# First block's index queries left out, blocks normalised in the order 2-3-4-1, side steps moved, rows handled singly

## The edit

The projection of the index queries leaves out block 1 (token rows 0 to 127), with its copy, rotation and transposes. The blocks go through the first normalisation in the order 2, 3, 4, 1 (numbers 1, 2, 3, 0 in the code). One of the three gained scalings of blocks 2 to 4 stays in side step 23, two go to 24. The queries of head 0 move from after row 11 of step 6 to after rows 7 and 11, their key scores from after row 15 to after rows 11 and 15. In step 5 VectorE adds three rows instead of six. GELU runs for each row instead of each pair.

```diff
@@ -60,6 +60,7 @@
 
 TOK_KINDS = ("qi", "kv", "q0", "q1")
 TOK_START = (0, 5, 9, 13)
+FIRST_ORDER = tuple(range(1, NT)) + (0,)
 U_KI = 4
 TURNS = {"qi": 4, "kv": 2, "ki": 1, "q0": 4, "q1": 4}
 TURN0 = {"qi": 0, "kv": 4, "ki": 6, "q0": 7, "q1": 11, "end": 15}
@@ -79,7 +80,7 @@
 G_TURN = G_SCALE + 1
 G_LAST = G_TURN + 1
 I_QUERY = 6
-BY_DVE = ((), (), (), (), (1, 4, 6, 9, 12, 14), (1, 4, 6, 9, 12, 14))
+BY_DVE = ((), (), (), (), (1, 4, 6, 9, 12, 14), (4, 9, 14))
 
 
 def pe_steps(n):
@@ -353,7 +354,7 @@
         block = ctx.enter_context(nc.Block())
         def gelu_groups(i, j):
 
-            return [[2 * j], [2 * j + 1]] if i == ITERS - 1 and j >= 6 else [[2 * j, 2 * j + 1]]
+            return [[2 * j], [2 * j + 1]]
 
         def for_all_iterations(eng, body, enter=None, leave=None):
 
@@ -380,7 +381,7 @@
 
                 sp.dma_start(xn_tok[:, b, :], x[b * P:(b + 1) * P, :]).then_inc(x_in[b], 16)
 
-            fetch_block(0)
+            fetch_block(FIRST_ORDER[0])
             sp.dma_start(cst, consts).then_inc(const_in, 16)
             sp.dma_start(par, params).then_inc(par_in, 16)
 
@@ -400,7 +401,7 @@
             for b in range(NT):
                 fetch(0, b)
                 if b + 1 < NT:
-                    fetch_block(b + 1)
+                    fetch_block(FIRST_ORDER[b + 1])
             for a in range(2):
                 sp.dma_start(qk_gain[:, a, :], rows[D + a * HD:D + (a + 1) * HD].partition_broadcast(P)).then_inc(gain_in, 16)
             sp.dma_start(g2row0, rows[0:D].partition_broadcast(P)).then_inc(g2row_in, 16)
@@ -509,15 +510,16 @@
             pe.wait_ge(const_in, 16)
             def turn_first(b):
 
-                turn_block(xn_tok[:, b, :], b + 1, 2 * b - 2, 4 + 2 * (b % 2), b > 1)
+                turn_block(xn_tok[:, FIRST_ORDER[b], :], b + 1, 2 * b - 2, 4 + 2 * (b % 2), b > 1)
 
             turn_first(0)
 
-            def first_product(q, b):
-
+            def first_product(q, p):
+
+                b = FIRST_ORDER[p]
                 pe.wait_ge(w_ready, q + 1)
                 if q == 0:
-                    pe.wait_ge(x_ready, 2 * b + 2)
+                    pe.wait_ge(x_ready, 2 * p + 2)
                 wh, wl = unit_parts(TOK_START[0] + q, 2)
                 tb = slice(b * P, (b + 1) * P)
                 for c in range(2):
@@ -540,11 +542,10 @@
                 turn_first(2)
                 first_product(3, 0)
                 first_product(2, 1)
+                first_product(3, 1)
                 turn_first(3)
-                first_product(3, 1)
                 for q in range(4):
-                    for b in range(2, NT):
-                        first_product(q, b)
+                    first_product(q, 2)
 
             def token_projection(g):
                 for q in range(4):
@@ -554,8 +555,8 @@
                     for b in range(NT):
                         n = NT * g + b
                         tb = slice(b * P, (b + 1) * P)
-                        if q == 0:
-                            pe.wait_ge(tp_out, n - 3)
+                        if q == 0 and n > NT:
+                            pe.wait_ge(tp_out, n - 4)
                         for c in range(2):
                             k = 2 * q + c
                             ins = split_product(banks[:, b, :], (x_hi[:, k, tb], xn_lo[:, k, tb]),
@@ -571,7 +572,7 @@
                     m = TURN0[kind] + j
                     if m >= 2:
                         pe.wait_ge(tt_out, m - 1)
-                    for b in range(NT):
+                    for b in range(kind == "qi", NT):
                         src = ki_raw[:, b, :] if kind == "ki" else raws[:, TOK_KINDS.index(kind) % 2, b, j * P:(j + 1) * P]
                         ins = pe.transpose(banks[:, 4 + m % 2, b * P:(b + 1) * P], src, ident)
                     ins.then_inc(tt_done, 1)
@@ -583,6 +584,7 @@
                     token_projection(g)
                 if kind == "qi":
                     pe.wait_ge(w_ready, U_KI + 1)
+                    pe.wait_ge(x_ready, 2 * NT)
                     wh, wl = unit_parts(U_KI, KC)
                     for k in range(KC):
                         ins = split_product(banks[:, 6, :], (wh[:, k, :], wl[:, k, :]), (x_hi[:, k, :], xn_lo[:, k, :]),
@@ -626,7 +628,7 @@
                         ins.then_inc(w_used, 1)
 
 
-            pe.wait_ge(tp_out, NT * len(TOK_KINDS))
+            pe.wait_ge(tp_out, NT * len(TOK_KINDS) - 1)
             channel_products(0, 20)
             token_turns("q1")
             channel_products(20, 4)
@@ -813,10 +815,10 @@
                             side(4 * i + q)
                         if i == I_QUERY:
                             for a in range(2):
-                                if q == 2:
+                                if q == 2 + a:
+                                    side_keyscore(r, 0, a)
+                                if q == 1 + a:
                                     side_query(r, 0, a)
-                                if q == 3:
-                                    side_keyscore(r, 0, a)
                         elif I_QUERY < i < I_QUERY + PH:
                             h = i - I_QUERY
                             if q in (1, 2):
@@ -836,12 +838,13 @@
                 full, (hi, lo) = slot_of(u)
                 act.activation(hi, full, ACT.Copy).then_inc(w_split, 1)
 
-            def split_norm(blocks, full):
-
-                for b in blocks:
+            def split_norm(*places):
+
+                for p in places:
+                    b = FIRST_ORDER[p]
                     for j in range(2):
-                        act.wait_ge(n_out, 2 * b + j + (1 if full is xn_block else 2 * NT + 1))
-                        act.activation(x_hi[:, 4 * j:4 * j + 4, b * P:(b + 1) * P], full(b)[:, 4 * j:4 * j + 4, :],
+                        act.wait_ge(n_out, 2 * p + j + 1)
+                        act.activation(x_hi[:, 4 * j:4 * j + 4, b * P:(b + 1) * P], xn_block(b)[:, 4 * j:4 * j + 4, :],
                                        ACT.Copy).then_inc(x_split, 1)
 
             def squares(n, src, col, junk):
@@ -857,24 +860,24 @@
             act.wait_ge(pad_set, 1)
             act.activation(st[:, 4, 15:16], scores[:, ITERS * 2 * NKEY:ITERS * 2 * NKEY + 1], ACT.Sqrt)
             def block_squares(b):
-                act.wait_ge(x_in[b], 16)
-                squares(b, xn_tok[:, b, :], b, square)
+                act.wait_ge(x_in[FIRST_ORDER[b]], 16)
+                squares(b, xn_tok[:, FIRST_ORDER[b], :], b, square)
 
             block_squares(0)
             root(0, 0, 1)
             split_weights(0, 0)
             block_squares(1)
-            split_norm([0], xn_block)
+            split_norm(0)
             root(1, 1, 1)
             split_weights(0, 1)
             block_squares(2)
             split_weights(0, 2)
             split_weights(0, 3)
             block_squares(3)
-            split_norm([1], xn_block)
+            split_norm(1)
             root(2, 2, 1)
             root(3, 3, 1)
-            split_norm([2, 3], xn_block)
+            split_norm(2, 3)
 
             def copy_out(g):
 
@@ -883,15 +886,14 @@
                     root(NT + g - 2, 0, (8, 16)[g - 2])
                 split_weights(0, TOK_START[g] + WSLOTS + 1)
                 split_weights(0, TOK_START[g] + WSLOTS + 2)
-                for b in range(NT):
-                    n = NT * g + b
+                for b in range(g == 0, NT):
                     if b < NT - 1:
-                        act.wait_ge(tp_done, (NT - 1) * g + b + 1)
+                        act.wait_ge(tp_done, (NT - 1) * g + b)
                     else:
                         act.wait_ge(w_used, TOK_START[g] + 4)
                     if b == 0 and g >= 2:
                         act.wait_ge(tt_done, TURN0[TOK_KINDS[g - 2]] + TURNS[TOK_KINDS[g - 2]])
-                    if g == 0 and b == 0:
+                    if g == 0 and b == 1:
                         act.wait_ge(n_sq, NT)
                     if TOK_KINDS[g] == "kv":
                         act.activation(raws[:, g % 2, b, 0:256], banks[:, b, 0:256], ACT.Copy).then_inc(part_out, 1)
@@ -908,7 +910,8 @@
                         act.activation(kiT_low[64:P], banks[64:P, 4 + m % 2, :], ACT.Copy).then_inc(tt_out, 1)
                         continue
                     dst = {"q0": qT[:, j, :], "q1": qT[:, 4 + j, :], "kv": kT[:, j % 2, :], "qi": qiT[:, j, :]}[kind]
-                    act.activation(dst, banks[:, 4 + m % 2, :], ACT.Copy).then_inc(tt_out, 1)
+                    first = P if kind == "qi" else 0
+                    act.activation(dst[:, first:], banks[:, 4 + m % 2, first:], ACT.Copy).then_inc(tt_out, 1)
 
             act.nop(nofuse=True).then_inc(cp_out, 4)
             for g, kind in enumerate(TOK_KINDS):
@@ -1066,7 +1069,7 @@
                     for n_gelu, ks in enumerate(gelu_groups(i, j)):
                         act.wait_ge(dot_done, r * PTOP + (i * PTOP + ks[-1] + 1))
```

(30 more changed lines are left out.)

## What the kernel has to compute

```python
def attend_block(args):                      # one block of 128 queries, t0 = 0, 128, 256, 384
    qb, qib, wib, t0 = args
    tq = t0 + jnp.arange(Q_BLOCK)
    dots = jnp.einsum('bqhd,bsd->bqhs', qib, ki) * IDX_SCALE
    iscore = jnp.einsum('bqh,bqhs->bqs', wib, jax.nn.relu(dots)).astype(jnp.float32)
    iscore = jnp.where((key_pos[None, :] <= tq[:, None])[None], iscore, -jnp.inf)
    _, sel = lax.top_k(iscore, k_sel)        # k_sel = 128
    valid = sel <= tq[None, :, None]
    ...                                      # attention over the selected keys

def reference(...):
    xn = rms_norm(h, norm1_g)
    proj = xn @ w_in                         # conv gates, q, k, v, index queries qi, index keys ki, merge gates
    ...
    h = h + merged @ w_o
    hn = rms_norm(h, norm2_g)
    # per token and each of 8 heads: 2 x 128 key scores, top 16 pairs, experts eidx
    ue = peer_u[eidx]; ve = peer_v[eidx]     # 128 gathered rows per token
    act = jax.nn.gelu(jnp.einsum('td,thkd->thk', xc, ue), approximate=False)
    h = h + jnp.einsum('thk,thkd->td', g * act, ve)
```

## Baseline

| | before |
|---|---|
| median of 3 runs | 1769.39 us (1766.31 to 1770.75) |
| profiled execution's own time / span | 1767.12 / 1765.2 us |
| TensorE matmul busy | 1518.1 us, 86% |
| VectorE busy | 1179.1 us, 67% |
| ScalarE busy | 647.8 us, 37% |
| GpSimd busy | 769.5 us, 44% |
| gathers (software queue) | 536.90 MB, 73.9% of 16 DMA engines' span |
| high part of a weight unit on ScalarE, mean | 1061 ns |
| low part of a weight unit on GpSimd, mean | 2436 ns |
| weight unit, median from issue to landing | 3.4 us |
| mean granted TensorE clock | 0.972 |

### One profiled run, no edit

How to read it: one execution, slowest core, us unless ns; L and a number is a source line. 1 busy time by engine, 2 the same in 40 slices (tenths; PEclk the granted TensorE clock), 3 DMA queues, 4 the chain that set the end, 5 groups by cost and what they waited for, 6 DMA issues and landing times.

```text
span 1765.2 us, 18239 instructions
## 1 busy us (share of the span) xinstructions
PE 1518.1 (86%) x4604; PEld 816.1 (46%) x4604; DVE 1179.1 (67%) x2818; ACT 647.8 (37%) x1794; POOL 769.5 (44%) x572
## 2 busy tenths in 40 slices
PE   7989999989899996899999987777777777778776
PEld 6867888857455443444444442333332323333332
DVE  4369973326788777566666766666677777666666
ACT  4344333313688323333333333333333333333333
POOL 1432444403444433344443444555555545545552
PEclk9999999999999998999999999999999999999999
DMA  4221222278999999989999999999999999999998
GB/s 164 84 72 60 95 95 91 88 296 324 421 411 397 418 411 365 399 342 420 419 419 417 387 415 421 422 421 416 418 423 422 421 421 418 418 392 422 422 422 366
DMA packets 94152, 602.59 MB, mean 341 GB/s; under 512 B 10369, under 2 KB 12801, under 8 KB 28545
## 3 DMA queue, kind: packets, MB, share of 16 engines
q0 software_dynamic: 73728, 536.90, 73.9%
q1 hardware_dynamic: 20352, 64.88, 10.4%
HBM read 599.65 MB, written 2.10 MB: 341 GB/s over the span
## 4 chain that ended last, share of the span: by engine, by line
PE 19%; DMA 17%; DVE 12%; issue 9%; POOL 2%; ACT 2%; DVEq 0%; POOLq 0%; ACTq 0%
DMA arena<-in_uv,eidx 17%; PE banks L804 14%; DVE arena L1519 4%; PE banks L778 4%; POOL arena L1141 2%; ACT ireg L1079 1%; DVE topi L1436 1%; DVE ireg L1437 1%; DVE topi L1443 1%; DVE kiT L1473 1%; DVE ireg L1466 0%; DVE ireg L1470 0%; DVE kiT L1433 0%; DVE kiT L1440 0%; PE banks L787 0%
## 5 line engine op out<-in xcount | busy, mean ns | idle before, releaser
L804 PE MATMUL banks<-arena,ireg 128*128 128x512 f32 x2000 | 946.8, 622 | 217.0 <-ACT ireg L1079 214.8
L1141 POOL DMA_INDIRECT arena<-in_uv,eidx x512 | 638.8, 1248 | 754.0 <-PE banks L804 544.3
L804 PEld LDWEIGHTS banks<-arena,ireg 128*128 128x128 f32 x2000 | 379.1, 197 | 761.0 <-issue 409.6
L1519 DVE CUSTOM_DVE_ANT_0 arena<-arena,tokmaj 128x1024 f32<-128x1024 f32 x384 | 463.9, 1225 | 269.9 <-DMA arena<-in_uv,eidx 266.6
L1068 ACT ACTIVATE kiT<-kiT 128x2 f32<-128x2 f32 (+1 forms) x258 | 52.4, 203 | 766.6 <-DVE kiT L1519 766.3
L1115 POOL TENSOR_TENSOR w_lo<-arena,w_hi 128x1024 fp32r<-128x1024 f32 x53 | 129.1, 2436 | 221.0 <-ACT w_hi L837 221.0
L1519 DVE CUSTOM_DVE_ANT_0 arena<-arena,xn 128x1024 f32<-128x1024 f32 x128 | 154.0, 1224 | 70.3 <-DMA arena<-in_uv,eidx 69.9
L1079 ACT ACTIVATE ireg<-cst,kiT 128x128 f32<-128x128 f32 x500 | 171.7, 387 | 11.0 <-PE banks L804 10.3
L500 PE MATMUL banks<-x_hi,w_hi 128*128 128x512 f32 x328 | 128.7, 392 | 0.0
L502 PE MATMUL banks<-x_hi,w_lo 128*128 128x512 f32 x328 | 127.7, 389 | 0.0
L501 PE MATMUL banks<-xn_lo,w_hi 128*128 128x512 f32 x328 | 127.6, 389 | 0.0
(11 more groups left out here) (175 smaller groups left out, 1289.7 us busy)
## 6 DMA issues: line engine op xcount, KB each, us to landing
arena<-in_w_units SPq DMA_DIRECT2D x105, 512.0 KB, 3.4
arena<-in_uv,eidx POOLq DMA_INDIRECT x512, 11.8
tokmaj<-in_x SPq DMA_DIRECT2D x4, 512.0 KB, 7.0
arena<-in_x SPq DMA_DIRECT2D x1, 1536.0 KB, 11.4
out_h<-arena SPq DMA_DIRECT2D x1, 1536.0 KB, 5.3
vreg<-in_keys_t SPq DMA_DIRECT2D x8, 128.0 KB, 12.2
arena<-in_rows SPq DMA_DIRECT2D x1, 512.0 KB, 9.6
arena<-in_x SPq DMA_DIRECT2D x1, 512.0 KB, 5.3
```

The lines of the kernel that those rows point to most:

```text
L804: ins = pe.matmul(banks[:, 4 + 2 * (blk % 2) + s, :], diag[:, n % DIAGS, :], slots[:, slot(k), D + s * 512:D + (s + 1) * 512], start=(head ...
L1141: pool.indirect_dma_start(slots[:, slot(k), :], None, uv, bass.IndirectOffsetOnAxis(eidx[:, i % 2, k:k + 1], 0)).then_inc(row_in[slot(k)], 16)
L1519: dve.tensor_tensor_reduce(out=slots[:, slot(k), 0:D], in0=slots[:, slot(k), 0:D], in1=token, scale=1.0, scalar=0.0, op0=ALU.mult, op1=ALU ...
```

## Expected

TensorE was taken to set the pace until about 400 us, the gathers afterwards. 1769.4 less 3 us (front) and 4 us (gathers) gave 1762.4; predicted 1762.5 us, range 1755 to 1770.

## Timing with the edit

Faster: a run takes 0.58% less time than it did.

The changed kernel took 1758.86 us (median of 7 runs, 1757.58 to 1762.33) against 1769.39 us before (7 runs, 1764.52 to 1771.16). The ratio is 0.9942 with a 95% interval of 0.9929 to 0.9955, so it is 10.3 us faster by the ratio (10.5 by the medians).

What follows compares the result with a forecast made beforehand.

Steps and rivals of the forecast that it cites:

- The front, 3 us: Index-query projection before about 400 us: 24 matmuls (5.5 us) and four transposes (0.5 us) saved, 2 to 3 us waited, net 3 us.
- The new block order costs nothing: First normalisation: the last block's values should be ready before the index keys want them, so no loss.
- The gathers, 4 us: After about 400 us: 5 and 8 us lost against 420 GB/s around 680 and 760 us; 4 of the 13 regained.
- two queries of 10.32 us split into two places: Gathers around 760 us, 8 us lost: splitting smooths the releases, but the key scores come hardly sooner.
- the loss near 680 us: Gathers at 367 GB/s, 5 us lost to VectorE's scalings and added rows; three rows, 3.6 us, go to TensorE.
- Single rows start half of TensorE's rows about 1.1 us sooner: Gathered rows: GELU for each row lets TensorE start half of its rows about 1.1 us sooner; no separate gain given.
- The extra GELU instructions run on a mostly idle engine: ScalarE during the gathered rows: the added GELU instructions fall on a mostly idle engine; no cost put in the sum.
- The strongest way to the slower side: Before 660 us full TensorE gets three more 1.7 us rows, gathers lose 5 us more, front gives nothing: 1775 us; slower 0.11.

## Review

### Why the prediction was right or wrong

The main cause of the 10.3 us is that rows are handled singly: GELU runs for each gathered row as soon as its own dot product is there, and no longer for a pair. That is worth about half. With it alone the kernel took 1760.87 us against 1767.51 for the kernel before, timed beside it (ratio 0.9971, 5.1 us), and beside the new front it is worth 5.3 us (0.9983 with the front alone, 0.9953 with both). The front (block 1's index queries left out, the new block order) gives 3.0 us. The remaining 2.0 us, which only moved side work could explain, are within the noise. That it is the even row's earlier start that counts was shown in part: with the changed kernel made to hold each even row until the odd row's dot product was done, and nothing else altered, it took 1769.77 against 1768.87 us (ratio 1.0013, 1.0002 to 1.0025), and the whole gain was gone. This hold overshoots, as it also makes the odd row's scaled identity 0.5 us later than pairs did (5.43 against 4.92 us after the even row's dot product began), so its 12.6 us are not the price of the early start.

**The forecast of 1762.5 us (faster, range 1755 to 1770)** had the right side and held 1758.86, but it was 3.6 us short. Its sum was 3 us from the front and 4 us from the gathers. Some of its nearness is luck: of the means it named for the gathers, the moved side work (pieces of the next blocks' normalisation, queries and key scores woven in between the gathered rows) gave nothing measurable and single rows alone gave 5.1 us.

**The front, 3 us: right.** Twenty-four matmuls at 0.23 us and four transposes are 6 us, and a wait for the index keys' weights was to take 2 to 3 of them back. The front alone measured 3.0 us (ratio 0.9983, 0.9971 to 0.9994). In the timeline of the kernel after, TensorE waits where it was expected to:

```profile
34.12 0.39 PE L503 MATMUL banks<-w_hi,xn_lo 128*128 128x512 f32 x1
37.35 0.79 PE L501 MATMUL banks<-x_hi,w_hi 128*128 128x512 f32 x1 [2.84 <-POOL w_lo L1118]
37.94 0.63 PE L502 MATMUL banks<-xn_lo,w_hi 128*128 128x512 f32 x1
38.37 0.63 PE L503 MATMUL banks<-x_hi,w_lo 128*128 128x512 f32 x1
...
40.41 0.39 PE L502 MATMUL banks<-xn_lo,w_hi 128*128 128x512 f32 x1
```

What the forecast did not have is the clock: after the idle 2.84 us matmuls start some 0.43 us apart instead of 0.23, which is the lower level of 1.2 GHz. The seven starts from 37.35 to 40.41 us take 3.06 us instead of 1.6, another 1.4 us. 6.0 less 2.8 less 1.4 leaves 1.8 us, near the lead of 2.33 us at the first routing (the point at which VectorE has written the first step's expert numbers). The Trainium skill, page "TensorE: Matmul & The Clock Gate", section "Wait — 56ns, not 53.3ns?", gives 426.7 ns from start to start for 512 columns at 1.2 GHz and 215.7 at 2.4; the trace agrees with both within 15 ns.

**The new block order costs nothing: right.** In the kernel after TensorE never waits for a normalised block between its first product and the index keys; its two waits there, 0.6 and 2.8 us, are for weights.

**The gathers, 4 us: the term that was mis-sized.** Of the 10.3 us about 7 lie there (10.3 less the front's 3.0). The forecast counted 13 us of lost rate near 680 and 760 us and gave back 4 of them for three things together: less work for VectorE, single rows, and two queries of 10.32 us split into two places. The moved side work alone (the split queries and key scores, the scalings spread, three rows fewer on VectorE) gave a ratio of 1.0002 (0.9991 to 1.0012), and the split queries and key scores alone 0.9995 (0.9982 to 1.0008). With this side work put back and the rest of the change kept, the kernel was 8.3 us faster than before (0.9953, 0.9936 to 0.9969), next to 10.3 with it. The forecast had seen itself that the scores come hardly sooner. What it had wrong is that the loss near 680 us is VectorE's and goes away with VectorE's work: with the side work alone the rate at 660 to 700 us rose from 367 to 400 GB/s, but at 700 to 740 us it fell from 391 to 363, and over 600 to 800 us it was 386 where it had been 384. With single rows alone and VectorE's work as before, the rate at 660 to 700 us rose to 395 and that over 600 to 800 us to 393.

**Single rows start half of TensorE's rows about 1.1 us sooner: right in kind, and undervalued.** The forecast named this beside the loss near 680 us and gave it no price of its own; single rows measured 5.1 us (0.9960 to 0.9982). Where both dot products follow at once, an even row's first matmul starts 2.28 us after its dot product where it was 3.48. In the mean over all even rows the scaled identity is ready 1.65 us sooner (2.66 us after the dot product's start, from 4.31), 1.3 us in steps 4 to 7 and 1.9 us from step 8 on. With single rows alone the profiled execution went from 1.5 us behind at the routing of step 4 to 3.0 us ahead at that of step 7. After step 16 the earlier start counts for nothing: with or without a hold from step 8 on the gathers run at 419 and 420 GB/s with a DMA share of 1.01. With that late hold, 5.1 us of the 10.3 were lost, all by the routing of step 16 (4.8 us behind there); how much of this is the early start and how much the odd row's delay was not separated.

**The extra GELU instructions run on a mostly idle engine: right over the whole, not everywhere.** ScalarE's busy time rose from 647.8 to 770.9 us. But from 484 to 568 us it was 81% busy before and is 87% busy after, and between the routings of steps 2 and 4, in this stretch, each of the four kernels with single rows and no hold there lost 2.2 us of its lead, those with pairs 0 to 0.9 us. The gathers' rate there hardly changed (403 and 402 GB/s) and the lead was back by step 7, so the cost is small. The Trainium skill, page "ScalarE: Activation LUTs", section "What ACT_TABLE_LOAD costs", gives 186 ns and 0.83 ns for each column for an instruction with immediate scale and bias, and about 93 ns more for an operand read from a column; the trace agrees within 16 ns, with 201 ns for GELU on one column and 295 ns for the product with a scale from a column.

**The strongest way to the slower side** was TensorE, full before 660 us, getting three more rows, at 1775 us. With the moved side work alone, these rows among it, the kernel took 1767.84 us against 1767.51: together they cost nothing that can be measured.

What stays open: whether the moved side work gives anything beside single rows (2.0 us, give or take nearly 4), and how the 12.6 us of the hold in every step divide between the even row's earlier start and the odd row's delay of 0.5 us.

### What to carry to other kernels

In a ring fed by gathers, look at the time from a row's arrival to its slot coming free, and not only at busy shares: an instruction that serves two rows makes the first wait for the second. On an engine that mostly waits, two small instructions were better than one joint one while the ring was short of free slots (5.1 us here); once the transfers ran without a gap, an even row 1.9 us sooner made no difference. Look at the engine's busiest stretch too, not at its mean. A shallower dip in the transfer rate is no gain by itself: compare the rate over a stretch that holds the neighbours of the dip. Work taken off TensorE early in a stage may run into its weight pipeline, and the wait may cost clock besides.

### What the runs showed of the hardware

An idle stretch of TensorE of only 2.84 us, after sixteen microseconds of steady matmuls, was followed by six matmuls at the lower clock. In the kernel with the hold in every step this wait was 2.75 us and the granted clock between 34 and 42 us stayed at 1.00; in the kernel with the hold from step 8 on it was 2.72 us and the clock 0.88 from 34 to 38 us and 0.69 from 38 to 42 us; with the front alone 2.89 us, and 1.00 and 0.57. So nearly the same gap cost the clock in one execution and not in another.

ScalarE's busy time rose by 123 us while GELU itself grew only from 52.4 to 102.8 us. Most of the rest is about the same number of small instructions standing alone: the weights' products went from 123.1 to 150.8 us and the scaled identities from 171.7 to 202.0 us. Pairs in a row overlap (two products of 0.29 us take 0.48 us), single ones don't.

While the gathers ran without a gap the DMA engines of this one core moved 418 GB/s (before) and 420 GB/s (after) over 660 us (1060 to 1720 us), with a DMA share of 1.01.
